# Two transformer blocks on one core: the second half's residual and sum of squares of three norms, moved behind the first normalized tiles

## What was changed

In norms 3, 4 and 5 the residual of the second half of the last tile moves in VectorE's stream from ahead of the norm to behind its first two scaled tiles. Its square moves in ScalarE's stream behind the first rounded tile, and its sum of squares moves in TensorE's stream from the end of the last job to behind the products of two tiles of the first pair (`STAT_AT = 2`). The exponential of the second half stands one rounded tile earlier than before. The last norm (6) keeps its order.

```diff
+STAT_AT = 2
...
                 exp_half(n, 0)
+                z_half(n, 0, 0)
                 square_last(n, 1)
-                for k in range(KD):
+                for k in range(1, KD):
                     z_half(n, 0, k)
-                    if k == 2:
+                    if k == STAT_AT:
                         log_half(n, 1)
-                    elif k == 5:
+                    elif k == STAT_AT + 2:
                         exp_half(n, 1)
...
                 if behind:
                     behind()
-                half_stats(n, 1)
+                if n == 6:
+                    half_stats(n, 1)
...
                     for k in range(KD):
+                        if (h, k) == (0, STAT_AT):
+                            half_stats(n, 1)
                         pe.wait_ge(zlo_done, nbase[n] + KD * h + k + 1)
...
-            def norm(n):
+            def norm(n, gate):
                 s = NORMS[n]
-                wait_residual(dve, RES[n], 8)
+                residual_half(n, gate, 0)
+                wait_residual(dve, RES[n], 7)
                 dve.wait_ge(res_half, n - 2)
...
                 for h in range(2):
+                    if h:
+                        wait_job_out(dve, J[RES[n]] + 7)
                     dve.wait_ge(rs_done, RS0[n] + h + 1)
                     for k in range(KD):
+                        if (h, k) == (0, 2):
+                            residual_half(n, gate, 1)
```

More of the change, by code:

```diff
@@ L2155, in split_lo, with residual_half @@
                                   ALU.subtract).then_inc(split_done, 1)
-            def residual_last(n, gate):
+            def residual_half(n, gate, h):
                 job = J[RES[n]] + 7
[L2160 to L2173, removed]
-            def norm(n):
+                if h == 0:
+                    dve.wait_ge(half_mm, n - 2)
+                else:
+                    dve.wait_ge(marks, plan.full[job])
+                c = job_half(n, h)
+                off = 0 if n == 5 else META
+                x, o = xT[:, 7, off + c.start:off + c.stop], ps[:, 2 * (job % 2) + h, 0:c.stop - c.start]
+                if gate is not None:
+                    ins = dve.scalar_tensor_tensor(out=x, in0=o, scalar=mod[:, gate + 7:gate + 8], in1=x,
+                                                   op0=ALU.mult, op1=ALU.add)
+                else:
+                    ins = dve.tensor_tensor(x, o, x, ALU.add)
+                ins.then_inc(emptied[job % 2] if h else res_half, 1)
+            def norm(n, gate):
                 s = NORMS[n]
-                wait_residual(dve, RES[n], 8)
+                residual_half(n, gate, 0)
+                wait_residual(dve, RES[n], 7)
                 dve.wait_ge(res_half, n - 2)
@@ L2495, in _ @@
                     residual(J["wo"] + j, T1, 16, j, None, 0)
-            residual_last(3, 16)
-            norm(3)
+            norm(3, 16)
             read_mod(5)
@@ L2516, in ffn @@
                                 residual(job0 + j, T, f["g2"], j, None, 0)
-                        if c == 2:
-                            residual_last(4, f["g2"])
                         continue
@@ L2528, in ffn @@
                                 rows_out(j - 2)
-                        residual_last(6, None)
+                        residual_half(6, None, 0)
+                        residual_half(6, None, 1)
                         rows_out(6)
@@ L2702, in _ @@
             ffn(0)
-            norm(4)
+            norm(4, FFNS[0]["g2"])
             link(dve.memset(S5[:, :, :, 0:1], 0.0))
@@ L2961, in _ @@
                     residual(J["out"] + j, T3, None, j, None, 0)
-            residual_last(5, None)
-            norm(5)
+            norm(5, None)
             ffn(1)
```

## What the kernel has to compute

```python
def rms_norm(x, g):
    xf = x.astype(jnp.float32)
    y = xf * lax.rsqrt(jnp.mean(xf * xf, axis=-1, keepdims=True) + EPS)
    return (y * g.astype(jnp.float32)).astype(x.dtype)
...
        x = x + g1[:, None] * mix                                              # norm 3 follows
        h2 = rms_norm(x, g_ffn_norm[l]) * (1.0 + sc2[:, None]) + sh2[:, None]
        u = causal_depthwise_conv(h2 @ w_up[l], w_conv[l], b_conv[l])
        gate, val = jnp.split(u, 2, axis=-1)
        x = x + g2[:, None] * ((jax.nn.silu(gate) * val) @ w_down[l])          # norm 4 follows, before w_in of block two
...
        h = h + merged @ w_out[l]                                              # norm 5 follows
        z = rmsnorm(h, ffn_norm_g[l])
        u = causal_dwconv(z @ w_up[l], conv_w[l], conv_b[l])
```

## Baseline

| what | value |
| --- | --- |
| time, median of 3 runs | 1750.63 us (1747.38 to 1750.98) |
| time of the profiled execution | 1747.48 us |
| span of the profiled execution | 1745.7 us |
| TensorE busy | 1691.8 us, 97% of the span |
| VectorE busy | 1092.8 us, 63% |
| ScalarE busy | 744.8 us, 43% |
| GpSimd busy | 298.2 us, 17% |
| granted TensorE clock, mean | 0.994 |

### Its profile

How to read it: one execution, slowest core, us unless ns; L and a number is a source line. 1 busy time by engine, 2 the same in 40 slices (tenths; PEclk the granted TensorE clock), 3 DMA queues, 4 the chain that set the end, 5 groups by cost and what they waited for, 6 DMA issues and landing times.

```text
span 1745.7 us, 32410 instructions
## 1 busy us (share of the span) xinstructions
PE 1691.8 (97%) x12781; PEld 1503.0 (86%) x12781; DVE 1092.8 (63%) x1748; ACT 744.8 (43%) x1111; POOL 298.2 (17%) x286
## 2 busy tenths in 40 slices
PE   5999999999999999899999999999999999999998
PEld 4876666788888888799999999999999999989986
DVE  6866586777664568855858664344753766754633
ACT  4467574455332342632323545446323643322323
POOL 2112296211000002532005221110102000000002
PEclk8999999999999999999999999999999999999999
DMA  9463532443333232263435752332543233332332
GB/s 313 122 145 97 161 114 80 130 91 113 95 91 105 85 103 69 79 182 118 132 102 156 225 142 87 99 117 80 166 117 96 74 96 90 91 97 85 96 95 75
DMA packets 321167, 201.18 MB, mean 115 GB/s; under 512 B 51279, under 2 KB 303814, under 8 KB 320918
## 3 DMA queue, kind: packets, MB, share of 16 engines
q1 hardware_dynamic: 300976, 160.79, 32.4%
q0 software_dynamic: 7952, 24.83, 4.7%
q10 hardware_dynamic: 12118, 13.88, 2.3%
HBM read 177.75 MB, written 17.24 MB: 112 GB/s over the span
## 4 chain that ended last, share of the span: by engine, by line
PE 84%; DVE 6%; ACT 4%; SPq 2%; issue 2%; DMA 1%; POOL 1%; ACTq 0%; DVEq 0%; POOLq 0%
PE ps L1467 69%; SPq L854 2%; PE ps L1769 1%; DVE wlo L2154 1%; PE ps L1608 1%; PE ps L1795 1%; PE ps L1779 1%; PE ps L1667 1%; PE ps L1999 1%; PE ps L1682 1%; PE ps L1584 1%; DVE acol L2229 1%; ACT whi L912 1%; DMA xrow<-in_x_dram 1%; PE ps L1925 0%
## 5 line engine op out<-in xcount | busy, mean ns | idle before, releaser
L1467 PE MATMUL ps<-zhi,whi 128*128 128x258 f32 (+2 forms) x2072 | 639.1, 308 | 1.4 <-ACT ub L1201 0.6
L1467 PE MATMUL ps<-zlo,whi 128*128 128x258 f32 (+2 forms) x2072 | 633.4, 306 | 0.0
L1467 PE MATMUL ps<-zhi,wlo 128*128 128x258 f32 (+2 forms) x2072 | 632.0, 305 | 0.0
L1467 PEld LDWEIGHTS ps<-zhi,whi 128*128 128x128 f32 x2072 | 390.8, 189 | 25.6 <-issue 2.2
L2154 DVE TENSOR_TENSOR wlo<-stage,whi 128x1024 fp32r<-128x1024 f32 x256 | 324.2, 1268 | 136.1 <-ACT whi L912 124.1
L1467 PEld LDWEIGHTS ps<-zlo,whi 128*128 128x128 f32 x2072 | 390.2, 188 | 19.5 <-issue 1.2
L1467 PEld LDWEIGHTS ps<-zhi,wlo 128*128 128x128 f32 x2072 | 390.8, 189 | 18.2
L912 ACT ACTIVATE whi<-stage 128x1024 fp32r<-128x1024 f32 x256 | 269.4, 1055 | 309.3 <-PE ps L1467 260.2
L1467 PE MATMUL ps<-ghi,whi 128*128 128x512 f32 x340 | 134.7, 396 | 0.0
L1467 PE MATMUL ps<-glo,whi 128*128 128x512 f32 x340 | 134.2, 395 | 0.0
L1467 PE MATMUL ps<-ghi,wlo 128*128 128x512 f32 x340 | 134.0, 394 | 0.0
(11 more groups left out here) (426 smaller groups left out, 2827.2 us busy)
## 6 DMA issues: line engine op xcount, KB each, us to landing
stage<-in_w_up_dram SPq DMA_DIRECT2D x88, 512.0 KB, 3.8
stage<-in_w_in_dram SPq DMA_DIRECT2D x74, 512.0 KB, 4.0
stage<-in_w_down_dram SPq DMA_DIRECT2D x32, 512.0 KB, 4.0
ring<-in_w_ada_dram POOLq DMA_DIRECT2D x24, 512.0 KB, 4.3
adab<-in_w_ada_dram SPq DMA_DIRECT2D x16, 512.0 KB, 8.0
stage<-in_w_down_dram SPq DMA_DIRECT2D x16, 384.0 KB, 3.4
stage<-in_w_o_dram SPq DMA_DIRECT2D x8, 512.0 KB, 4.0
ring<-in_w_ada_dram SPq DMA_DIRECT2D x8, 512.0 KB, 3.7
```

The lines of the kernel that those rows point to most:

```text
L1467: last = pe.matmul(out, w(a, k), x(k, t0, t1), start=(k == 0 and a is whi and x is x_hi), stop=(k == ks - 1 and a is wlo))
```

## Expected

TensorE was taken as the limit before and after. Per norm, 0.3 us of idle, 0.4 of square and 0.6 of logarithm wait gave 1.3 us, 3.9 us in three; likeliest time 1754.2 us, range 1750.5 to 1757.5.

## Measured

Run time stayed within half a per cent, up by 0.36%.

The changed kernel took 1756.7 us (median of 6 runs, 1753.91 to 1759.4) against 1750.34 us for the kernel before (6 runs, 1747.38 to 1752.91). The ratio is 1.0036 with a 95% interval of 1.0025 to 1.0046, so the change costs about 6.3 us (1756.7 - 1750.34 = 6.36).

The account below looks back on a forecast made before the run.

Parts of the forecast that it names:

- moving the residual, the square and the sum out of the pause frees nothing: Handover in each norm: the first scaling still starts when the first half's exponential ends, so moving them gains no time.
- the order of the streams costs 1.3 us a norm, 3.9 us in three: ScalarE's chain up to scaling the second half: 0.3 idle, 0.4 square and 0.6 logarithm wait, 1.3 us a norm.
- idle ahead of the square: ScalarE, after the first rounding: the square waits for VectorE's two scalings and the residual, about 0.3 us.
- its length: ScalarE: the square of the second half now stands in the chain of waits, 0.4 us.
- the logarithm's wait: ScalarE: the sum behind two tiles' products ends near 346.6, the table load near 346.0; the logarithm waits another 0.6 us.
- the first product: TensorE: the residual on VectorE pushes the first complete tile, and with it this product, back by 0.4 us.
- the other two norms act as the first, which was counted three times: Three norms show the same order in the trace, so the first was costed, 1.3 us, and counted three times, 3.9 us.
- The way it could have come out not slower: TensorE brings the sum within the logarithm's 1.28 us table load; only 0.7 us a norm lost, time 1752.7 us.

## Review

### Why the prediction was right in direction and range, and short by a term

**The main cause.** The kernel got 0.36% slower, 6.3 us, mainly because the sum of squares of the second half now stands behind two tiles' products on TensorE. Moved alone into the kernel before, it lost as much as the whole change: a ratio of 1.0036, interval 1.0022 to 1.0049. With the sum alone put back ahead of them, the changed kernel was left at a ratio of 1.0010 (interval 1.0001 to 1.0019); in the trace of that run the square of the second half, with the idle time ahead of it in ScalarE's stream, still cost about 0.7 us in norms 3 and 4. The sum's new place costs in two ways. The logarithm on ScalarE, behind which all the roundings of the next tiles stand, has to wait for those products. And TensorE's pause ahead of them, which the sum used to break in two (1.27 and 0.93 us in norm 3), became one of more than 3 us; in norms 4 and 5 the granted clock then fell to half just while the logarithm was waiting. With 20 products whose results are overwritten put into that pause the clock stayed at 1.00 in all three norms and the loss was 0.18% (interval 0.07% to 0.29%).

**That moving the residual, the square and the sum out of the pause frees nothing was right.** The first scaled tile starts 0.22 us after the exponential of the first half in the changed kernel, 0.23 us before. VectorE's 0.52 us of idle ahead of that tile, ended by the exponential, had said so in the profile before.

**That the order of the streams costs 1.3 us a norm, 3.9 us in three, was right.** Norm 3, with the clock at 1.00, lost 1.22 us, and with the pause filled the three norms lost 1.22, 1.35 and 1.22 us, 3.79 together. The single terms were near too: idle ahead of the square 0.28 us (0.3), its length 0.42 (0.4), the logarithm's wait 0.53 us (0.6), the first product 0.39 us later after the exponential (2.44 in place of 2.05; 0.4). The time that was forecast is 0.3 us short of its own sum: 1750.63 and 3.9 us make 1754.5 us, not 1754.2.

**That the other two norms act as the first, which was counted three times, is the step that failed.** Norms 4 and 5 lost 1.96 and 2.79 us in the profiled execution. The prediction counted TensorE's products at their full clock (two tiles of about 0.7 us each) and did not ask what the longer pause does to it. In norm 5 the same twelve products, up to the start of the sum, took 2.64 us (1357.99 to 1360.63) in place of 1.51 us in norm 3 (346.11 to 347.62), the sum itself 1.02 in place of 0.59, and the logarithm waited 2.21 in place of 0.53 us. That is 0.6 and 1.6 us that filling the pause took away again (1.96 to 1.35, 2.79 to 1.22), 2.2 us in the profiled execution; the time lies 2.5 us above the forecast of 1754.2, and 2.2 us above the 1754.5 of its sum. That the two agree so closely is in part luck, since single executions differ by several us outside the norms. It was TensorE's products that took longer, but the wait which grew by it was ScalarE's. The time fell within the range (up to 1757.5 us) by the range's width, as nothing in the sum stood for the clock.

**The way it could have come out not slower** was that the sum would end within the logarithm's table load; with 0.45 for a time within 0.2% and 0.46 for a slower one, the prediction hardly told the two apart. Behind two tiles' products the sum does not end in time: the logarithm's wait was 0.53 us with the clock at 1.00. Put back ahead of these products it does, with the ratio of 1.0010 given above.

### What to carry to other kernels

Work that stands in an engine's pause can cost nothing there, and once it is moved behind other work of that engine it delays whatever waits for its result: here the pause was free for the sum, and the place behind two tiles' products kept the logarithm waiting. Before work is moved out of a pause of TensorE, see how long the pause becomes without it: what looked like filler kept the clock at its upper level. And where an effect is counted several times, look at each place, for the same order of instructions gave 1.22, 1.96 and 2.79 us.

### What the runs showed of the hardware

The granted clock did not follow the length of TensorE's pause alone. It fell around pauses of 2.80 and 3.18 us (sum moved alone, norms 5 and 4), 2.86, 2.92 and 3.29 us (sum put back, norms 5, 3 and 4), and 3.14 and 3.58 us (changed kernel, norms 5 and 4), and stayed at 1.00 after 2.87 and 3.25 us (norm 3 with the sum moved alone, and in the changed kernel). With the pauses of the kernel before (at most 1.63 us in one piece) it stayed up in all three norms of the profiled execution, whose mean was 0.994. Over 23 executions of that kernel the mean ran from 0.990 to 0.995, so in most of them the clock was low for longer; no trace shows where. In norm 4 of the changed kernel it fell only about 1.3 us after TensorE had taken up work again (first product at 728.72; 0.76 on average over 729 to 731, 0.50 from 731). The Trainium skill, page "TensorE: Matmul & The Clock Gate", section "Why this matters for your kernels", advises against TensorE gaps above a certain length between bursts of matmuls. The filled pause, with 1.00 throughout, agrees; the 2.87 and 3.25 us that left the clock up beside the 2.80 us around which it fell show that here length did not decide alone.

At the low level the products of norm 5 follow each other at 0.21 to 0.22 us in place of 0.12, and the two matmuls of the float32 sum take 1.02 in place of 0.59 us. How much of this a kernel feels depends on who waits: with the sum put back ahead of the products, the clock fell in all three norms, and only norm 5 lost more than the order of the streams explains (1.63 us against 0.70 and 0.65).
